# Second and fourth row sums of the seven-product operands on GpSimd

**Profiler page.** How to read it: one execution, slowest core, us unless ns; L and a number is a source line. 1 busy time by engine, 2 the same in 40 slices (tenths; PEclk the granted TensorE clock), 3 DMA queues, 4 the chain that set the end, 5 groups by cost and what they waited for, 6 DMA issues and landing times.

```text
span 1217.4 us, 23314 instructions
## 1 busy us (share of the span) xinstructions
PE 1192.0 (98%) x9189; PEld 1173.9 (96%) x9189; DVE 887.7 (73%) x1430; ACT 512.7 (42%) x1125; POOL 245.0 (20%) x190
## 2 busy tenths in 40 slices
PE   9999999999999899998999999999999999999997
PEld 9899999999998899998999999999999999999996
DVE  5987576664656567799877889888888475567676
ACT  6665745634141454454322332222222235455542
POOL 1000010101020000000023256656763120000011
PEclk9999999999998999999999999999999999999999
DMA  9420101006374242244344466667666376686466
GB/s 307 117 92 19 36 19 38 19 1 107 53 100 94 82 147 71 78 132 122 96 148 157 148 211 223 226 222 243 227 220 202 111 247 194 204 256 188 145 153 119
DMA packets 174012, 169.56 MB, mean 139 GB/s; under 512 B 23144, under 2 KB 126456, under 8 KB 173376
## 3 DMA queue, kind: packets, MB, share of 16 engines
q1 hardware_dynamic: 171728, 164.56, 45.8%
q0 software_dynamic: 2176, 3.52, 1.8%
HBM read 116.50 MB, written 52.58 MB: 139 GB/s over the span
## 4 chain that ended last, share of the span: by engine, by line
PE 62%; DVE 5%; issue 1%; ACT 1%; DVEq 0%; ACTq 0%
PE pair L1832 33%; PE pair L1872 18%; PE pair L1791 6%; PE pair L1574 2%; DVE mix L2315 1%; DVE mix L2340 1%; DVE w_lo L2273 1%; DVE qinv L2311 1%; PE pair L1763 0%; PE pair L1704 0%; PE pair L1774 0%; DVE act_lo L2323 0%; DVE mix L2478 0%; DVE acc L2377 0%; DVE mix L2298 0%
## 5 line engine op out<-in xcount | busy, mean ns | idle before, releaser
L1832 PE MATMUL pair<-act_hi,w_hi 128*128 128x258 f32 x704 | 199.6, 284 | 4.3 <-DVE w_lo L2273 2.7
L1832 PE MATMUL pair<-act_hi,w_lo 128*128 128x258 f32 x704 | 198.9, 283 | 0.0
L1832 PE MATMUL pair<-act_lo,w_hi 128*128 128x258 f32 x704 | 198.7, 282 | 0.0
L1872 PE MATMUL pair<-a_ring,w_hi 128*128 128x258 f32 x1056 | 189.6, 282 | 0.6 <-DVE mix L2478 0.4
L1574 PE MATMUL pair<-act_hi,w_hi 128*128 128x344 f32 x528 | 178.3, 338 | 0.0
L1574 PE MATMUL pair<-act_hi,w_lo 128*128 128x344 f32 x528 | 170.7, 323 | 0.0
L1574 PE MATMUL pair<-act_lo,w_hi 128*128 128x344 f32 x528 | 170.3, 323 | 0.0
L1872 PEld LDWEIGHTS pair<-a_ring,w_hi 128*128 128x128 f32 x1056 | 162.5, 189 | 1.6 <-DVE mix L2478 0.9
L1118 ACT ACTIVATE w_hi<-rawx 128x512 fp32r<-128x512 f32 (+3 forms) x100 | 69.6, 696 | 196.7 <-PE pair L1832 79.7
L1832 PE MATMUL pair<-s_hi,w_hi 128*128 128x258 f32 x528 | 149.4, 283 | 0.0
L1832 PE MATMUL pair<-s_hi,w_lo 128*128 128x258 f32 x528 | 149.3, 283 | 0.0
(11 more groups left out here) (326 smaller groups left out, 2660.6 us busy)
## 6 DMA issues: line engine op xcount, KB each, us to landing
raw<-w_up_dram SPq DMA_DIRECT2D x26, 512.0 KB, 5.2
a_in<-h_sums SPq DMA_DIRECT2D x44, 258.0 KB, 3.1
rawx<-w_gate_dram SPq DMA_DIRECT2D x22, 512.0 KB, 4.8
w_quarter<-w_down_dram SPq DMA_DIRECT2D x44, 256.0 KB, 3.9
w_sums<-w_quarter SPq DMA_DIRECT2D x44, 256.0 KB, 4.5
rawx<-w_sums SPq DMA_DIRECT2D x44, 256.0 KB, 3.9
raw<-w_in_dram SPq DMA_DIRECT2D x18, 512.0 KB
h_scratch<-mix SPq DMA_DIRECT2D x23, 258.0 KB, 2.1
```

Of the source, the lines that this page charges most:

```text
L1832: mm = pe.matmul(pair[psum_pair(n)][:, s, 0:QW], a[:, r, half + k, :], b, start=(k == 0 and i == 0), stop=(k == 3 and i == 2))
L1872: mm = pe.matmul(dpair(mt)[:, s, 0:a.shape[1]], b[:, cut], a, start=(m == 0 and n == 0), stop=(m == HALVES - 1 and n == 2))
```

**Timings so far.**

| what | value |
|---|---|
| three runs, us | 1215.19, 1219.07, 1221.21 (median 1219.07) |
| profiled execution, us | 1219.23, span 1217.4 |
| granted TensorE clock | 0.991 of full |
| TensorE busy | 1192.0 us, 98% of the span |
| VectorE busy | 887.7 us, 73% |
| ScalarE busy | 512.7 us, 42% |
| GpSimd busy | 245.0 us, 20% |
| chain that ended last | TensorE 62%, VectorE 5%, ScalarE 1% of the span |

**Reference program.**

```python
x = x + _rmsnorm(mix, g_post_mix)
h2 = _rmsnorm(x, g_pre_ffn)
ffn = (jax.nn.silu(h2 @ w_gate) * (h2 @ w_up)) @ w_down
x = x + _rmsnorm(ffn, g_post_ffn)
```

**Change tried.** S2 and S4 leave VectorE's sequence of early steps and are made by GpSimd, with the same operands and in the same places in memory; S1 and S3 stay on VectorE. GpSimd waits for S1 and S3 of a quarter, makes S2, waits for its own result, and makes S4. ScalarE waits for GpSimd's count ahead of the split of S2 and S4. The semaphore of the attention's value differences is renamed and counts on.

```diff
             1: [("p_root", 3), ("x2", 3, 0)], 2: [("x2", 3, 1)], 3: [("X", 3), ("S", 1, 0), ("S", 3, 0)], 4: [("q_sum", 3)],
-            5: [("X", 4), ("S", 2, 0), ("S", 4, 0)], 6: [("q_root", 3), ("h2", 3, 0)], 7: [("X", 5), ("h2", 3, 1)],
-            8: [("S", 1, 1), ("S", 3, 1)], 9: [("X", 6), ("S", 2, 1), ("S", 4, 1)], 10: [("L", 2)], 11: [("X", 7), ("L", 1)],
+            5: [("X", 4)], 6: [("q_root", 3), ("h2", 3, 0)], 7: [("X", 5), ("h2", 3, 1)],
+            8: [("S", 1, 1), ("S", 3, 1)], 9: [("X", 6)], 10: [("L", 2)], 11: [("X", 7), ("L", 1)],
...
+        def row_differences(i):
+            r = QW * (1 - i)
+            a11, a12 = mix[:, 0:4, HALF + r:HALF + r + QW], mix[:, 4:8, HALF + r:HALF + r + QW]
+            pool.wait_ge(sem("s_sum"), 2 * i + 2)
+            pool.tensor_tensor(a11, mix[:, 4:8, r:r + QW], a11, ALU.subtract).then_inc(sem("pool_diff"), 1)
+            pool.wait_ge(sem("pool_diff"), DIFFS + 2 * i + 1)
+            pool.tensor_tensor(a12, a12, a11, ALU.subtract).then_inc(sem("pool_diff"), 1)
+
+        row_differences(0)
+        row_differences(1)
...
         def sum_high(which):
             for i in range(2):
-                act.wait_ge(sem("s_sum"), (4 if which in (2, 4) else 2) + 4 * i)
+                if which in (2, 4):
+                    act.wait_ge(sem("pool_diff"), DIFFS + 2 * i + 2)
+                else:
+                    act.wait_ge(sem("s_sum"), 2 * i + 2)
...
         def sum_rows(which, i):
...
-            dst, x, y, op = {1: (a22, a21, a22, ALU.add), 3: (a21, a11, a21, ALU.subtract),
-                             2: (a11, a22, a11, ALU.subtract), 4: (a12, a12, a11, ALU.subtract)}[which]
+            dst, x, y, op = {1: (a22, a21, a22, ALU.add), 3: (a21, a11, a21, ALU.subtract)}[which]
...
-            if which == 2:
-                dve.wait_ge(sem("s_sum"), 4 * i + 2)
-            if which == 4:
-                dve.wait_ge(sem("s_sum"), 4 * i + 3)
             dve.tensor_tensor(dst, x, y, op).then_inc(sem("s_sum"), 1)
```

More of the change, by code:

```diff
@@ L579, in with_prev @@
         return sum(v % NBLK > 0 for v in range(i + 1))
+    DIFFS = with_prev(NITEM - 1)
     def both_groups(x):
@@ L1028, in _ @@
                         pool.wait_ge(sem("at_pv"), i - 1)
-                    pool.tensor_tensor(v_diff[:, e, :], vrow[:, j - 1, :], vrow[:, j, :], ALU.subtract).then_inc(sem("at_vd"), 1)
+                    pool.tensor_tensor(v_diff[:, e, :], vrow[:, j - 1, :], vrow[:, j, :], ALU.subtract).then_inc(sem("pool_diff"), 1)
             for step in recurrence_steps(tick):
@@ L1666, in _ @@
                         pe.wait_ge(sem("at_ptp"), with_prev(i))
-                        pe.wait_ge(sem("at_vd"), with_prev(i))
+                        pe.wait_ge(sem("pool_diff"), with_prev(i))
                         mm = pe.matmul(out, v_diff[:, e, :], pt_prev[:], start=False, stop=True)
@@ L2328, in sum_rows @@
             r = QW * (1 - i)
-            a11, a12 = mix[:, 0:4, HALF + r:HALF + r + QW], mix[:, 4:8, HALF + r:HALF + r + QW]
-            a21, a22 = mix[:, 0:4, r:r + QW], mix[:, 4:8, r:r + QW]
-            dst, x, y, op = {1: (a22, a21, a22, ALU.add), 3: (a21, a11, a21, ALU.subtract),
-                             2: (a11, a22, a11, ALU.subtract), 4: (a12, a12, a11, ALU.subtract)}[which]
+            a11, a21, a22 = mix[:, 0:4, HALF + r:HALF + r + QW], mix[:, 0:4, r:r + QW], mix[:, 4:8, r:r + QW]
+            dst, x, y, op = {1: (a22, a21, a22, ALU.add), 3: (a21, a11, a21, ALU.subtract)}[which]
             if which == 1:
```

**After the run.** The kernel needs nearly the same time, 0.42% more.

| | kernel before | with the change |
|---|---|---|
| median of 15 runs, us | 1219.19 (1215.19 to 1222.35) | 1225.18 (1220.38 to 1227.97) |
| ratio to before | | 1.0042, 95% interval 1.0031 to 1.0052 |
| span of the profiled execution, us | 1217.4 | 1222.6 |
| TensorE busy, us | 1192.0 | 1192.5 |
| VectorE busy, us | 887.7 | 889.6 |

The kernel became slower by 0.42%, about 5 us. Two of all the executions timed for this text, one of the kernel before and one of an experiment, ran at a granted clock of 0.748, took over 1440 us and are left out of every figure.

What follows compares the result with a forecast made beforehand. It took VectorE's order of work between about 545 and 572 us to bound TensorE. Losses of 2 us (first pair) and 2.7 us (second pair) made it near 4.7 us slower: 1223.7 us, range 1217.5 to 1229.

Steps and rivals of the forecast that it cites:

- GpSimd's price per operation: In the early channel-mixer products, each 1032-element subtraction on GpSimd was estimated at 2.5 us, a dependent pair at 5 us.
- The engines block each other: Where GpSimd and VectorE both work on SBUF operands, one waits for the other's whole operation, some 2.5 us per blocking.
- First pair: S2 and S4 of the first quarter, near 545 us beside VectorE's square sums: VectorE about 2 us late.
- Second pair: S2 and S4 of the second quarter: ScalarE's rounding and the last early weight tile wait 2 to 3 us more.
- The gain given up: Taking two pairs of row sums, 2.50 us each, off VectorE could alone remove most of 4.2 us of TensorE waits.

Runs made afterwards that it cites:

- second pair alone: The change with S2 and S4 of the first quarter back on VectorE, only those of the second quarter on GpSimd; ratio to the kernel before 1.0031.
- first pair behind the squares: The change, but GpSimd begins S2 and S4 of the first quarter only when the square sums are done; ratio to the kernel before 1.0019.

**Why the prediction was right, and what it left out.**

The prediction was 1223.7 us, a loss of 4.7 us; the change measured 1225.18 us, a loss of 5.1 us by the ratio of 1.0042 (3.8 to 6.3 us by its interval). The main cause is the one it named: GpSimd's subtractions and VectorE's operations on two SBUF tensors shut each other out for whole operations, and TensorE stands still behind both meetings. Its two longest waits in the early products are now 3.5 us for the sums of squares, where it waited for nothing, and 3.2 us for the last early weight tile, where it waited 1.6. That the number came out so near is in part luck, because the sum left out a term, the clock (below).

In what follows, the stage is the stretch from the first row sum on VectorE to TensorE's start on the last early weight tile. It took 29.76 us before and 34.77 with the change, 5.01 us more. The prediction had said that a shift there would reach the end whole, and it did: behind the stage TensorE waits 0.4 us in either kernel, and the profiled execution as a whole was 5.2 us longer.

**GpSimd's price per operation.** The prediction scaled a 516-element subtraction to 2.5 us for 1032 elements; undisturbed it took 2.42 us, and 2.8 to 3.3 us where VectorE was at work, against 1.23 us on VectorE. Right.

**The engines block each other.** It read this from an operation of 1.23 us that had taken 2.25 us beside GpSimd. In the changed kernel the two additions of squares, 1.96 us before, took 5.85 us: the first ended 1.11 us after GpSimd's first subtraction, GpSimd's second 2.21 us after that, and the second addition 0.56 us after that. The Trainium skill's page "GPSIMD Engine Reference" (section "Specifications") says that GpSimd's SBUF interfaces are shared with VectorE and contended by VectorE instructions with two SBUF inputs or in a two-port mode. The traces agree on the two inputs, and no run here shows a two-port mode: beside GpSimd a weight split with two SBUF inputs took 3.46 us for 1.22, while a reciprocal with one input kept its 1.75 us and a read from PSUM its 0.68. With GpSimd's operations cut into four the additions took 2.56 us, which is what turns of whole operations give and a proportional sharing would not.

**First pair, about 2 us.** The prediction had VectorE about 2 us late, by two blockings less the 2.5 us of work removed. With only this pair on GpSimd the kernel was 2.3 us slower (1.0019, interval 1.0004 to 1.0034), the stage 2.56 us longer. Letting GpSimd begin only when the squares were done took the loss of the whole change from 5.1 to 2.3 us, and the stage from 34.77 to 32.03 us, though its results came later. The size was right (the prediction's own terms, twice 2.5 less 2.5, make 2.5 rather than 2), and this also shows that it is the meeting that costs there, not the lateness of the result. The path was in part another: with this pair alone VectorE was 1.5 us late behind the squares, and the rest came by the next weight tile. Its load, behind a store of VectorE's in SyncE's queue, landed so late that VectorE idled 0.98 us for the tile's rounding.

**Second pair, 2 to 3 us.** The prediction had ScalarE's rounding, and behind it the last early weight tile, wait for a longer pair. With only this pair on GpSimd the stage was 2.10 us longer; the pair ends that much later, ScalarE waits for it, and the rounding of the weight tile stands behind that in ScalarE's order. Right. The timed loss was 3.8 us (1.0031, interval 1.0016 to 1.0047, that is 2.0 to 5.7 us).

**What was left out: the clock.** The prediction counted the waits and not what follows them. After TensorE had stood for 3.5 and for 3.2 us, its granted clock was 0.50, the 1.2 GHz level, for some 3 us each time. The first fall lies within the stage, and it is not shown that it made the stage longer: VectorE's own work ended at 562.79 us, where TensorE's slowed matmuls ended at 562.71. The second comes behind the stage, and by the granted clock I estimate 1.7 us for it. The profiles show less than that by itself. From the end of the stage to the end of the execution the change took 1.3 us more than the kernel before. Two other kernels, the second pair alone and the subtractions cut into pieces, whose clock stayed down for 5 us and more, took 2.0 and 2.4 us more; three whose clock did not fall there took 0.4 to 1.3 us more. The timed runs say that the falls are no accident of one execution: over 15 runs with the change the mean granted clock was 0.9890, over 49 of the kernel before 0.9912. The difference, 0.0022 of 1222 us, is 2.7 us (standard error 0.8), an estimate from above, since it counts clock withheld while TensorE stood.

In the profiled execution the stage adds 5.0 us and the rest behind it 1.3 us, but the stage was entered 1.1 us earlier, by work that the change does not touch: 5.2 us in all. So a term that the sum lacked and an earlier entry nearly cancel, which is why part of the nearness is luck. The fall is not certain either: two other kernels with waits of 3.3 and 3.2 us in the same place stayed at 0.50 for the next 5 us in one and at 1.00 throughout in the other.

**The gain given up.** The prediction said that the removal taken alone could remove most of the 4.2 us of waits. That was too much: with the four subtractions made by nobody the kernel was 1.2 us faster (0.9990, interval 0.9979 to 1.0000, so at the edge of no change), and the stage 1.5 us shorter. ScalarE then waits 3.8 us each for two weight tiles still on their way from HBM, and VectorE behind it 1.3 and 1.9 us. That part did not enter the sum, since the sum took the removal as 2.5 us off VectorE's queue and not as TensorE's gain.

**What to carry to other kernels.**

Moving an operation with two SBUF inputs to an idle GpSimd doesn't take it out of VectorE's way: while GpSimd's version ran, VectorE's operations with two SBUF inputs waited for its end, and GpSimd's version took twice as long (2.42 against 1.23 us). Before such a move look at what VectorE does in that window. Where it read PSUM or a single tensor, nothing was lost in these traces (0.68 and 1.75 us, as without GpSimd); where it is on a chain that another engine waits for, a later start of GpSimd can be worth more than an early one (here the stage was 2.7 us shorter with the later start). Look also at what stands behind the moved result in another engine's order: here a weight tile's rounding stood behind it in ScalarE's. An order with that tile ahead of the split was not run. A standstill of TensorE of some 3 us is to be priced above its length, since the matmuls behind it may run at half the clock.

**What was not expected of the hardware.**

A stall of nearly the same length did and did not bring the clock down: 3.27 us of idle TensorE ahead of 26 matmuls in 5 us at a mean clock of 0.54 with the second pair alone (575 to 580 us), and 3.25 us ahead of this stretch with the first pair behind the squares:

```profile
575.00:580.00 5.00, 5.00 (x43) 4.97 (x42) 3.78 (x6) 2.77 (x4) 0.00 (x0) 1.00 0.63 174
```

17 matmuls more in the same 5 us. What decides between the two was not tried.

Cutting GpSimd's operation into four lengthened it by 0.4 us: with VectorE idle four pieces took 2.82 us (the last pair's second subtraction) against 2.42 us whole. The second pair was 1.9 us longer in pieces, 5.21 + 2.82 against 2.82 + 3.28 us; the cut itself accounts for 0.8 of it, and the extra turns for the other 1.1.
